# Three head sums of the RWKV mixer as two rounded matmuls each, split in place

## What was changed

The sums "var" (of the pair before), "ss" and "bo" are formed from two float32r operands instead of one float32 operand. ScalarE copies the operand into a float32r tile, the high part; VectorE subtracts the high part from the operand and writes the difference, the low part, over the operand; TensorE multiplies `half_ones`, also as float32r, with both parts into the same PSUM columns. The high parts lie over the tiles `YX`, `T1`, `LZ` and `sYX`. The "mean" sum stays as it was, and so does the last pair's "var". In TensorE's order "var" and "ss" go behind the projection block (i + 1, 0, 2) instead of ahead of it. VectorE's setup makes `half_ones_r` once.

```diff
@@ setup
+        dve.tensor_tensor(K.half_ones_r[:, :], K.half_ones[:, :], K.derived[:, 1:2].broadcast_to([P, P]), ALU.add)
...
@@ MixB.__init__
+        self.sum_high = [K.at(f"b_sum_high{n}", [P, T], F32R, high_at + n * WIDE) for n in range(2)]
...
+        self.rs_low = K.at("b_rs_low", [P, T], F32R, rs_at)
+        self.e4_low = K.at("b_e4_low", [P, T], F32R, e_at + 4 * WIDE)
+        self.raw_low = [K.at(f"b_raw_low{n}", [P, T], F32R, at + 4 * RAW) for n, at in enumerate((raw0_at, X_AT - 3 * 4 * RAW))]
@@ MixB.pe
+        def split_sums(i, name, high, low):
+            for c in range(NT):
+                cols, out = slice(c * TC, (c + 1) * TC), ps[:, B.of(f"{i}.{name}{c}"), 0:TC]
+                pe.wait_ge(*B.emptied(f"{i}.{name}{c}"))
+                pe.wait_ge(*at(f"dve.B.{i}.{name}_low"))
+                pe.matmul(out, K.half_ones_r[:, :], high[:, cols], start=True, stop=False)
+                pe.matmul(out, K.half_ones_r[:, :], low[:, cols], start=False, stop=True)\
+                    .then_inc(s.sem, s.step(f"pe.B.{i}.{name}{c}"))
...
             unit(i + 1, 0, 1)
+            if not live:
+                sums(i - 1, "var", self.rs, f"act.B.{i - 1}.sq{{c}}")
+                break
+            unit(i + 1, 0, 2)
             if i:
-                sums(i - 1, "var", self.rs, f"act.B.{i - 1}.sq" + ("" if live else "{c}"))
-            if not live:
-                break
-            sums(i, "ss", self.e[4], f"act.B.{i}.kk2")
-            unit(i + 1, 0, 2)
+                split_sums(i - 1, "var", self.sum_high[0], self.rs_low)
+            split_sums(i, "ss", self.sum_high[1], self.e4_low)
             unit(i + 1, 1, 0)
...
             unit(i + 1, 2, 0)
-            sums(i, "bo", raw[1], f"dve.B.{i}.rk")
+            split_sums(i, "bo", self.sum_high[0], self.raw_low[i % 2])
@@ MixB.act
                 act.activation(rs[:], before[2][:, 0:T], ACT.Square).then_inc(s.sem, s.step(f"act.B.{i - 1}.sq"))
+                act.wait_ge(*at(f"act.B.{i - 1}.sq"))
+                act.wait_ge(*at(f"pe.B.{i - 1}.GWa1e1"))
+                act.activation(self.sum_high[0][:, :], rs[:], ACT.Copy).then_inc(s.sem, s.step(f"act.B.{i - 1}.var_high"))
             evacuate(i + 1, 0, 0)
...
                     .then_inc(s.sem, s.step(f"act.B.{i}.kk2"))
+                act.wait_ge(*at(f"act.B.{i}.kk2"))
+                act.activation(self.sum_high[1][:, :], self.e[4][:], ACT.Copy).then_inc(s.sem, s.step(f"act.B.{i}.ss_high"))
             evacuate(i + 1, 0, 1)
...
             evacuate(i + 1, 1, 1)
+            act.wait_ge(*at(f"dve.B.{i}.rk"))
+            act.activation(self.sum_high[0][:, :], raw[1][:, 0:T], ACT.Copy).then_inc(s.sem, s.step(f"act.B.{i}.bo_high"))
             evacuate(i + 1, 1, 2)
@@ MixB.dve
+            def low_part(owner, name, dst, src, high):
+                dve.wait_ge(*at(f"act.B.{owner}.{name}_high"))
+                dve.tensor_tensor(dst[:, :], src, high[:, :].bitcast(F32), ALU.subtract)\
+                    .then_inc(s.sem, s.step(f"dve.B.{owner}.{name}_low"))
+
...
                 self.shifted(dve, i, 1)
+                if i:
+                    low_part(i - 1, "var", self.rs_low, self.rs[:], self.sum_high[0])
                 dve.wait_ge(*at(f"act.B.{i}.w2"))
...
                 done(dve.tensor_copy(self.mid[:, 0:NB], tiles[:, :, P // 2 - 1]), "mid")
+                low_part(i, "ss", self.e4_low, e4, self.sum_high[1])
                 dve.wait_ge(*at(L + "mid"))
...
             done(dve.tensor_tensor(r0, r0, e3, ALU.mult), "bT")
+            low_part(i, "bo", self.raw_low[i % 2], r1, self.sum_high[0])
             done(dve.tensor_tensor(r, r, e4, ALU.mult), "rT")
```

More of the change, by code:

```diff
@@ L164, in __init__ @@
         self.half_ones = self.at("half_ones", [P, P], F32, o); o += 512
+        self.half_ones_r = self.at("half_ones_r", [P, P], F32R, o); o += 512
         self.masks = self.at("masks", [P, MASKS, P], U8, o); o += MASKS * P
@@ L1582, in dve_masks @@
         dve.wait_ge(K.sem("constants_loaded"), 6 * 16)
+        dve.tensor_tensor(K.half_ones_r[:, :], K.half_ones[:, :], K.derived[:, 1:2].broadcast_to([P, P]), ALU.add)\
+            .then_inc(K.plan.steps["dve"].sem, K.plan.steps["dve"].step())
         dve.tensor_copy(K.masks[:], K.masks_in[:]).then_inc(s.sem, s.step("dve.setup.masks"))
@@ L2419, in __init__ @@
         self.e = [take(f"e{n}", [P, T]) for n in range(5)]
+        self.L = take("L", [P, 2, 4, 64])
+        high_at = a
         self.YX = take("YX", [P, 2, 2, 4, 64])
-        self.L, self.T1, self.LZ = (take(n, [P, 2, 4, 64]) for n in ("L", "T1", "LZ"))
+        self.T1, self.LZ = (take(n, [P, 2, 4, 64]) for n in ("T1", "LZ"))
+        self.sYX = take("sYX", [NS, 2, 2, NS])
+        self.sum_high = [K.at(f"b_sum_high{n}", [P, T], F32R, high_at + n * WIDE) for n in range(2)]
+        assert high_at + 2 * WIDE <= a
         self.KA, self.RB, self.RK = (take(n, [P, 2, 4, P]) for n in ("KA", "RB", "RK"))
+        rs_at = a
         self.rs = K.at("b_rs", [P, T], F32, a)
@@ L2428, in __init__ @@
         self.S = take("S", [P, NB + 1, 64])
-        self.sYX = take("sYX", [NS, 2, 2, NS])
         self.sA = take("sA", [NS, 2, P])
@@ L2446, in __init__ @@
         self.reset = take("reset", [P, T], BF16)
+        raw0_at = a
         self.raw = [[take(f"raw0{n}", [P, RAW]) for n in range(3)], raw1]
+        self.rs_low = K.at("b_rs_low", [P, T], F32R, rs_at)
+        self.e4_low = K.at("b_e4_low", [P, T], F32R, e_at + 4 * WIDE)
+        self.raw_low = [K.at(f"b_raw_low{n}", [P, T], F32R, at + 4 * RAW) for n, at in enumerate((raw0_at, X_AT - 3 * 4 * RAW))]
         self.sL, self.sT1 = (take(n, [NS, 2, NS]) for n in ("sL", "sT1"))
```

## The program it belongs to

```python
kk = heads(k * k_k)
kk = kk / jnp.maximum(jnp.sqrt(jnp.sum(kk * kk, -1, keepdims=True)), 1e-12)      # "ss"
...                                                                             # scan over the tokens gives y
mean = jnp.mean(y, -1, keepdims=True)                                           # "mean"
var = jnp.mean(jnp.square(y - mean), -1, keepdims=True)                         # "var"
y = ((y - mean) * lax.rsqrt(var + LNX_EPS)).reshape(B_, T, W) * lnx_w + lnx_b
bonus = jnp.sum(r_h * k_h * r_k, -1, keepdims=True) * v_h                       # "bo"
out = (y + bonus.reshape(B_, T, W)) * g
```

## Where the time went without the edit

| | before |
|---|---|
| median of 3 runs | 3312.18 us (3310.84 to 3315.19) |
| time of the profiled execution | 3316.99 us |
| its span | 3315.2 us |
| TensorE matmul busy | 3178.5 us, 96% |
| VectorE busy | 2171.6 us, 66% |
| ScalarE busy | 1171.5 us, 35% |
| GpSimd busy | 1089.3 us, 33% |
| the six pairs of the RWKV mixer | from about 477 to 1215 us of the span |

### Profiler output for the unedited kernel

The page is one execution under the profiler, slowest core; times in us unless marked ns, Lnnn a source line. Parts: engine busy times, 40 slices in busy tenths (PEclk is TensorE's granted clock), DMA queues, the critical chain, the costliest instruction groups (busy, mean ns, idle before and its releaser), DMA issues. The chain is left out here.

```text
span 3315.2 us, 74986 instructions
## 1 busy us (share of the span) xinstructions
PE 3178.5 (96%) x31728; PEld 3007.5 (91%) x31728; DVE 2171.6 (66%) x3016; ACT 1171.5 (35%) x2377; POOL 1089.3 (33%) x630
## 2 busy tenths in 40 slices
PE   7999889999999989999999999999998999999998
PEld 6999768888888879999999999999997999999998
DVE  5112774665666658666788884566546976668888
ACT  3344222332332434444433352221212444443334
POOL 3322110110114013444455533222202354445543
PEclk9999889999999999999999999999998999999999
DMA  5113540100101112444544411111113144455442
GB/s 167 65 59 103 184 134 9 33 30 9 37 30 53 59 35 74 147 142 141 199 143 143 143 59 58 60 66 60 59 53 117 49 146 143 143 192 169 143 143 92
DMA packets 151200, 322.71 MB, mean 97 GB/s; under 512 B 16904, under 2 KB 50356, under 8 KB 150744
## 3 DMA queue, kind: packets, MB, share of 16 engines
q1 hardware_dynamic: 106480, 242.53, 22.4%
q10 hardware_dynamic: 44392, 75.42, 6.7%
HBM read 227.12 MB, written 93.12 MB: 97 GB/s over the span
## 5 line engine op out<-in xcount | busy, mean ns | idle before, releaser
L247 PE MATMUL psum<-act_hi,w_hi 128*128 128x352 f32 x2088 | 704.7, 338 | 25.1 <-issue 7.3
L247 PE MATMUL psum<-act_hi,w_lo 128*128 128x352 f32 x2088 | 677.6, 325 | 0.0
L247 PE MATMUL psum<-act_lo,w_hi 128*128 128x352 f32 x2088 | 676.6, 324 | 0.0
L232 POOL TENSOR_TENSOR w_hi<-w_raw,derived 128x1024 fp32r<-128x1024 f32 x83 | 163.1, 1965 | 1421.8 <-PE psum L247 1342.9
L247 PEld LDWEIGHTS psum<-act_hi,w_hi 128*128 128x128 f32 x2088 | 397.4, 190 | 54.0 <-issue 23.1
L247 PEld LDWEIGHTS psum<-act_lo,w_hi 128*128 128x128 f32 x2088 | 398.6, 191 | 2.5 <-issue 0.2
L247 PEld LDWEIGHTS psum<-act_hi,w_lo 128*128 128x128 f32 x2088 | 397.8, 190 | 0.0
L1064 PE MATMUL psum<-ff_near,ff_w_hi 128*128 128x264 f32 x2048 | 379.5, 286 | 4.3 <-issue 1.5
L1064 PEld LDWEIGHTS psum<-ff_near,ff_w_hi 128*128 128x128 f32 x2048 | 317.5, 188 | 10.2 <-issue 9.6
L1064 PE MATMUL psum<-ff_far,ff_w_hi 128*128 128x264 f32 x1536 | 286.2, 287 | 8.9 <-ACT ff_b L1196 6.7
L1064 PE MATMUL psum<-ff_near,ff_w_lo 128*128 128x264 f32 x1024 | 291.1, 284 | 0.0
(11 more groups left out here) (565 smaller groups left out, 7370.7 us busy)
## 6 DMA issues: line engine op xcount, KB each, us to landing
ff_du_raw<-u SPq DMA_DIRECT2D x224, 264.0 KB, 2.8
w_raw<-weights SPq DMA_DIRECT2D x84, 512.0 KB, 3.3
u<-ff_stage SPq DMA_DIRECT2D x128, 264.0 KB, 2.3
ff_raw<-mlp SPq DMA_DIRECT2D x64, 512.0 KB, 3.9
u<-ff_side SPq DMA_DIRECT2D x96, 264.0 KB, 3.7
s_cache<-cache_a ACTq DMA_DIRECT2D x32, 512.0 KB, 7.1
ff_dt<-mlp SPq DMA_DIRECT2D x64, 256.0 KB, 4.5
ff_dt<-mlp SPq DMA_DIRECT2D x32, 512.0 KB, 7.2
```

The lines of the kernel that those rows point to most:

```text
L232: pool.tensor_tensor(hi, raw, self.zeros, ALU.add).then_inc(s.sem, s.step())
L247: last = pe.matmul(out, w[:, k, :], h[:, k, cols], start=(start and k == ks[0] and m == 0), stop=(stop and k == ks[-1] and m == 2))
```

## Expected

It took TensorE as full in each pair's head with VectorE nearly as full behind it; 4 x 4 us lost in pairs 1 to 4 less 1.4 us gained gave about 15 us slower, 3327 us, range 3312 to 3339 us.

## On the chip

Run time went up by 0.75%.

The changed kernel takes 3342.07 us (median of 5 runs, 3338.76 to 3350.03); the kernel before, on the same chip, 3313.71 us. The ratio is 1.0075 with a 95% interval of 1.0056 to 1.0093, so the change costs about 25 us (28 us between the two medians). The forecast was 15 us. The median of 3342.07 us lies 3 us above the upper end of the forecast's range; 3313.71 us times the ratio is 3338.6 us, just inside it.

A forecast was written before the change was run, and what follows sets the result against it.

The forecast's parts named there:

- VectorE takes over what TensorE gives up, and that makes it slower: Head of each pair: the change moves work from full TensorE to nearly full VectorE; chance of slower 0.78.
- TensorE saves 0.7 us for each group of three sums, 12 us in all: Sums "var", "ss" and "bo": a float32 group takes 1.65 us, six float32r matmuls 0.96 us; 17 groups save 12 us.
- Two subtractions shift VectorE by 2.5 us: Two low parts of 1.25 us each come ahead of "rk" on VectorE and shift it by 2.5 us.
- GpSimd's split stretches VectorE's operations by 1.7 us or more each: One or two such stretches fall ahead of the low part of "bo", which then ends at about 755.0 to 757.
- the forecast's sum without any stretch: Operand of "bo" ready at 748.4 + 2.5 + 1.1 + 1.25 = 753.3: shift, ScalarE's copy, low part.
- TensorE waits ahead of "bo" for its low part: Against 3 us of slack, "bo" starts 3.6 to 5.5 us later than before, then saves its 0.7 us.
- In the head of each pair TensorE works without a wait: Starting point before the change: TensorE never waits in a pair's head, and VectorE is nearly as full behind it.
- pair 0 has more slack and gains 1.4 us: First pair: more slack and no "var" sum, so it gets 1.4 us faster.
- 3 to 5 us lost in each of pairs 1 to 4: Late start of "bo" less its saving: 3 to 5 us lost a pair, 4 us as the middle.
- nothing in pair 5: Last pair: GpSimd splits less there, so its loss was put at zero.

## Looking back

### Why the prediction had the direction right and the size too small

The cause of the loss, in one sentence: VectorE's stretch from the subtraction of the mean to the clamp of "ss" (the maximum that keeps it from zero) became 6.1 us longer and TensorE's work beside it 1.6 us shorter, which is 4.4 us more than the 3.3 us of slack between them, so that TensorE waits 4.4 us in each of pairs 1 to 4 (pairs are counted from 0). When GpSimd's weight splits were held back this wait fell to 0.5 us and the kernel was 0.18% faster than the one before, instead of 0.75% slower. A second term, TensorE's lower granted clock, is at the end of this section; where it comes from is not shown.

The third pair shows this in numbers (us). The first column is VectorE from the mean to the clamp, the second TensorE from the "mean" sum to the last group of its matmuls for the gate, the third TensorE's wait for the bank that ScalarE empties behind the clamp.

| kernel | VectorE | TensorE | wait | time against before |
|---|---|---|---|---|
| before | 13.19 | 20.61 | 0 | 1 |
| changed | 19.29 | 18.98 | 4.41 | 1.0075 |
| only the new order of TensorE | 17.01 | 20.60 | 0.49 | 1.0006 |
| changed, without the three subtractions | 17.00 | 18.98 | 2.12 | 1.0018 |
| changed, with GpSimd's weight splits held back | 15.40 | 18.97 | 0.51 | 0.9982 |

In the changed kernel, 6.10 us of delay plus 1.63 us by which TensorE comes sooner, less the wait of 4.41, leaves a slack of 3.32 us. With that slack the other three waits would be 3.82 + 0.01 - 3.32 = 0.51, 3.81 + 1.63 - 3.32 = 2.12 and 2.21 + 1.64 - 3.32 = 0.53 us; measured 0.49, 2.12 and 0.51. The kernel before has the same slack without any fit: its bank was empty at 736.52 and TensorE came at 739.81, 3.29 us later. Subtractions and split each nearly fit into the slack by themselves, and together they don't.

Point by point:

- *VectorE takes over what TensorE gives up, and that makes it slower.* Right. Without the three subtractions the loss fell from 0.75 to 0.18%.
- *TensorE saves 0.7 us for each group of three sums, 12 us in all.* Right for each group: "var" and "ss" together save 1.6 us, "bo" 0.8 us, which is 13.8 us for 17 groups. Only a part of it shows in the time even where the new wait is gone: with GpSimd's splits held back the kernel is 0.18% faster than the one before, about 6 us (2 to 10).
- *Two subtractions shift VectorE by 2.5 us, and GpSimd's split stretches VectorE's operations by 1.7 us or more each.* Right: 2.2 us with the splits held back, and two operations stretched by 1.7 and 2.2 us. But the forecast was wrong on which split counts. It reckoned with the second of the two, ahead of "bo"; it was the first one, which the new order of TensorE releases before the clamp. The second came too late to matter: the low part of "bo" was ready 34.2 us after the mean, where the forecast's sum without any stretch gives 34.0.
- *TensorE waits ahead of "bo" for its low part.* Wrong, and this is the step that failed. In pairs 1 to 4 there is no such wait. TensorE is held three blocks earlier by a PSUM bank: its evacuation stands in ScalarE's order behind a logarithm that waits for the clamp. The forecast followed only the operand of the last of the three sums, not what else hangs on the first two. When that evacuation was moved forward (and one more with it), the predicted wait did appear, 6.1 us ahead of "bo" in the third pair, and the kernel took 3356.5 us, 1.24% more than the one before on the same chip. So the chain was the right one and the place wrong.
- *In the head of each pair TensorE works without a wait, and pair 0 has more slack and gains 1.4 us.* Wrong for pair 0: it waited 3.0 us for the same evacuation already before the change and 6.1 us after it, and gained 0.6 us.
- *3 to 5 us lost in each of pairs 1 to 4, nothing in pair 5.* Too little. The pairs lost 7.8, 5.0, 3.0 and 6.8 us, pair 5 4.0 us. Two terms were missing. Pair 5 waits too, 2.3 us at the same place in TensorE's order and 0.6 us at "bo". And after 4.4 us of idling TensorE's granted clock is at 0.50 (1.2 GHz) for some 4 us, which costs 1.9 us in the third pair; the forecast priced waits at full clock. That the head of the third pair lost 4.0 us, the middle of what was forecast for a pair, is luck: 4.4 us of another wait and 1.9 us that nobody had reckoned with, less 2.4 us saved, happen to give it.

The Trainium skill, "SBUF — State Buffer", section "SBUF: two separate sides", says that one pair of SBUF ports is shared as an exclusive lock: a GpSimd operation, or a VectorE operation with two SBUF inputs (against a GpSimd operation that reads SBUF) or in a two-port mode, holds it for the whole instruction, whichever starts first. The trace agrees: two operations on 8 columns, 0.16 and 0.17 us before, lasted 1.86 and 2.37 us and ended within 0.05 us of the end of a GpSimd instruction. The first has two SBUF inputs; the second is a copy, and the trace doesn't record its mode.

What stays open is the clock in the rest of the stage. Wait, clock behind it and savings make 3.9 us in the third pair, but pairs 1 and 4 lost 7.8 and 6.8 us. In both, the records show further stretches at the lower clock in the recurrence behind the head, about 678 to 686 us in pair 1, 1043 to 1051 and 1070 to 1078 in pair 4. Added up over the six pairs of one execution each (times in us; the third number is the time at a granted clock of 0.50, found in windows of 1 us; the last is the mean granted clock of all runs, where 1 is full speed, and for the kernel before it is that of its 25 runs on the second chip):

| kernel | six pairs | TensorE's waits | at the lower clock | mean clock of the runs |
|---|---|---|---|---|
| before | 739.5 | 35.1 | 20 | 0.982 |
| only the new order of TensorE | 743.2 | 38.6 | 24 | 0.982 |
| changed, without the three subtractions | 751.1 | 45.7 | 61 | 0.978 |
| changed, with GpSimd's weight splits held back | 746.3 | 39.6 | 61 | 0.980 |
| changed | 765.6 | 58.1 | 68 | 0.975 |

The changed kernel has 23.0 us more of waits than the kernel before and saves 13.8 us; that explains 9.2 of its 26.1 us. The other 16.9 us are left for the lower clock: 48 us more of it, which at half speed can cost at most 24 us. With the splits held back nearly all of the new waits are gone, but only 7 us of the lower clock. So most of the lower clock came with the float32r sums in these executions and not with the new wait, and it takes back most of what the sums save. This is an estimate from one execution of each kernel; the mean clocks of 5 to 25 runs each point the same way. Whether the float32r sums cause it, and how, was not settled.

### What to carry to other kernels

When work moves from a full engine to one that isn't the bottleneck, measure the slack between the two at every point where the first waits for the second, also by way of a third engine's order: here 3.3 us at a bank that ScalarE empties, and 7.7 us were put on it. An earlier release on the fast engine moves GpSimd's work as well; look at which of VectorE's operations it will then lie upon, and at what hangs on them. Two changes that are each nearly free alone can exceed one slack together, so undo them one by one before calling either the cause. And compare TensorE's granted clock over the whole stage: here the work saved on it showed only in part in the time.

### What the runs showed of the hardware

A VectorE operation's size says little about its cost beside GpSimd: 8 columns took 1.86 and 2.37 us, 32 columns 1.88 and 2.39 us, where the same operations take 0.16 to 0.25 us without it. It goes the other way too: GpSimd's second product of the split, which began 0.13 us behind a VectorE product of 1056 columns (735.45 against 735.32), took 3.37 us in the third pair and 2.36 us at 710.69, when VectorE was idle at first and then read PSUM.

A wait of 4.4 us on TensorE cost 6.3 us in the third pair, because the granted clock behind it was at 0.50. Behind waits of 2.1 us, in the kernel without the three subtractions, the clock was at 0.50 for 3 to 4 us in pairs 1, 3 and 4 and stayed at 1.00 in the third pair.
